# The second block's three norms: the root of each token multiplied after the matmuls instead of before them

## The diff under test

At the three norms x times the norm's weights goes into the matmuls, split as before, without the root. ScalarE makes the high part straight from x (`unrooted_high`), VectorE the low part (`unrooted_low`), for the second and third norm pair by pair in the turns of the units that finish x. The root of each token is copied to `roots`, and VectorE multiplies the results of the matmuls by it as it takes them out of PSUM: the projections, gate and up of the fourth feed-forward, and the last gate. ScalarE's Sigmoid and Silu then read SBUF. Token units on ScalarE take the root as a scale per partition. The sums and the spread of the first and second norm are issued amid the first two units behind the norm; those of the third stay where they were. The constants' loads (`second_loads`) come after the first norm's root.

```diff
+    h3 = [sb(f"b2_h3_{j}", [P, NC, S], F32R, b2) for j in range(2)]
...
+    roots = ssum[:, 1, 0:S]
+    two_roots = ssum[:, 1:2, 0:S].to_broadcast([P, 2, S])
+    UNROOTED = {6: h2, 7: h3, 8: h2}
...
-            feature_phase(f"gu{f}a", h, NC, 2, normed(i, X) if f >= 3 else None)
+            feature_phase(f"gu{f}a", h, NC, 2, normed(i, X) if f >= 3 else None,
+                          root_at(7, (0, 13), (1, 3)) if f == 4 else None)
...
-            feature_phase("w_in_a", h2, NC, 2, normed(6, X))
+            feature_phase("w_in_a", h2, NC, 2, normed(6, X), root_at(6, (1, 0), (1, 6)))
...
-        rstd(sum_in(6), X)
...
-        rstd(sum_in(7), X)
-        ffn(4, 7, h2, hid2)
+        ffn(4, 7, h3, hid2)
...
+        def unrooted_low(i, p):
+
+            h = UNROOTED[i]
+            dve.wait_ge(n_high[X], 4 * i + p + 1)
+            for c in (2 * p, 2 * p + 1):
+                ins = dve.scalar_tensor_tensor(h[1][:, c, :], x[:, c, 0:S], vec(IN2[i], c), h[0][:, c, :].bitcast(F32),
+                                               ALU.mult, ALU.subtract)
+            ins.then_inc(n_low[X], 1)
+
+        def keep_roots(i):
+            root_in(i, X)
+            dve.wait_ge(spread[X], sum_in(i) + 1)
+            dve.tensor_copy(roots, ps_s[:, X, 0:S]).then_inc(roots_kept, 1)
+            dve.wait_ge(roots_kept, i - 5)
...
+            if ph[:3] == "gu4":
+                n = FOURTH[u]
+                dve.wait_ge(unit_done, u + 1)
+                if HALVED[u] >= 2:
+                    dve.wait_ge(half_lo, HALVED[u] - 1)
+                dve.tensor_tensor(gate_tmp[:, j, cs], ps_g[:, 2 * j, cs], roots, ALU.mult).then_inc(rooted, 1)
+                dve.tensor_tensor(prod[:, j, cs], ps_g[:, 2 * j + 1, cs], roots, ALU.mult).then_inc(evac, 1)
+                dve.wait_ge(gate_made, GATED[u] + 1)
+                dve.wait_ge(evac, u + 1)
+                dve.tensor_tensor(prod[:, j, cs], prod[:, j, cs], gate_tmp[:, j, cs], ALU.mult).then_inc(prod_made, 1)
...
+            elif ph in ("w_in_a", "w_in_d") or ph == "w_in_b" and ul == 0:
+                dst = {"w_in_a": qk, "w_in_b": qk[:, 16:18, :], "w_in_d": gates}[ph]
+                dve.wait_ge(unit_done, u + 1)
+                if ph == "w_in_d" and ul == 0:
+                    dve.wait_ge(evac, u)
+                dve.tensor_tensor(dst[:, 2 * ul:2 * ul + 2, :], ps_g[:, 2 * j:2 * j + 2, 0:S], two_roots,
+                                  ALU.mult).then_inc(evac, 1)
+            if ph == "w_out":
+                unrooted_low(7, ul)
+            if ph == "dn4b" and ul % 2:
+                unrooted_low(8, ul // 2)
...
         def ple():
             last = last_of("dn4b")
-            low_half(last + 2, 1)
-            dve.wait_ge(evac, last + 1)
-            between(None, 8, h2)
-            low_ahead(last)
+            low_put_off(last)
+            keep_roots(8)
             turns(phase_units("ple_proj"))
             for u in phase_units("ple_gate"):
                 ul = UNITS[u].ul
                 two = slice(2 * ul, 2 * ul + 2)
 
-                dve.wait_ge(evac, u)
+                dve.wait_ge(unit_done, u + 1)
+                dve.tensor_tensor(gates[:, two, :], own_bank(u), two_roots, ALU.mult).then_inc(evac, 1)
+                dve.wait_ge(gates_made, NC + ul + 1)
...
-        between(5, 6, h2)
+        root_out(5, X)
+        out_mults(5, X, (0, 1))
+        out_adds(5, X, (0, 1))
+        out_mults(5, X, (2, 3))
+        unrooted_low(6, 0)
+        out_adds(5, X, (2,))
+        unrooted_low(6, 1)
+        out_adds(5, X, (3,))
+        unrooted_low(6, 2)
+        unrooted_low(6, 3)
...
-            return UNITS[u].elems > UNITS[u - 2].elems
+            return UNITS[u].elems > UNITS[u - 2].elems or UNITS[u - 2].phase == "ple_proj"
...
+        def unrooted_high(i, p):
+
+            for c in (2 * p, 2 * p + 1):
+                ins = act.activation(UNROOTED[i][0][:, c, :], x[:, c, 0:S], ACT.Copy, scale=vec(IN2[i], c))
+            ins.then_inc(n_high[X], 1)
...
+            if ph == "w_out":
+                act.wait_ge(evac, u + 1)
+                unrooted_high(7, ul)
+                squares(sum_in(7), X, ul, x)
+            if ph == "dn4b" and ul % 2:
+                act.wait_ge(evac, u + 1)
+                unrooted_high(8, ul // 2)
+                squares(sum_in(8), X, ul // 2, x)
...
         def projections():
+            root(sum_in(6), X)
+            second_loads()
             turns(phase_units("w_in_a", "w_in_b"))
...
-        high_half(last_of("dn4b") + 2, 1)
-        between(None, 8, h2)
-        high_ahead(last_of("dn4b"))
+        high_put_off(last_of("dn4b"))
+        root(sum_in(8), X)
         turns(phase_units("ple_proj", "ple_gate"))
```

More of the change, by code:

```diff
@@ L198, in build @@
     h2 = [sb(f"b2_h{j}", [P, NC, S], F32R, b2) for j in range(2)]
-    qk = sb("qk", [P, 18, S], F32, b2)
+    apart2 = ExitStack()
+    qk = sb("qk", [P, 18, S], F32, apart2)
+    apart2.close()
+    h3 = [sb(f"b2_h3_{j}", [P, NC, S], F32R, b2) for j in range(2)]
+    sb("skip2", [P, 2, S], F32, b2)
     gates = sb("gates", [P, 2 * NC, S], F32, b2)
@@ L385, in build @@
     gn_hi, gn_lo = sem("gn_hi"), sem("gn_lo")
+    roots_kept, gates_made, rooted, up_rooted, prod_made = (
+        sem(n) for n in ("roots_kept", "gates_made", "rooted", "up_rooted", "prod_made"))
     flat_made = sem("flat_made")
     angle_step, sines_made = sem("angle_step"), sem("sines_made")
-    br_logits, br_sig, br_turned, br_copied, br_made = (
-        sem(n) for n in ("br_logits", "br_sig", "br_turned", "br_copied", "br_made"))
+    br_logits, br_rooted, br_sig, br_turned, br_copied, br_made = (
+        sem(n) for n in ("br_logits", "br_rooted", "br_sig", "br_turned", "br_copied", "br_made"))
     r_square, r_summed, r_var, r_std, r_rows, r_spread, r_normed = (
@@ L520, in feature_phase, with root_at, beside @@
                              None if beside is None else lambda at, n=n: beside(n, at))
+        def root_at(i, sums_i, spread_i):
+            def beside(n, at):
+                if (n, at) == sums_i:
+                    sums(sum_in(i), X)
+                if (n, at) == spread_i:
+                    spread_out(sum_in(i), X)
+            return beside
         def norms_at(s, o, sums_o, spread_o, i, sums_i, spread_i):
@@ L916, in root_in, with out_mults @@
             root(sum_in(i), s)
-        def out_pairs(o, s, pairs):
+        def out_mults(o, s, pairs):
             for p in pairs:
@@ L923, in out_pairs, with out_adds @@
                 dve.tensor_tensor(slot(p, s), slot(p, s), spread_of(s), ALU.mult).then_inc(o_mult[s], 1)
+        def out_adds(o, s, pairs):
             for p in pairs:
@@ L927, in out_pairs @@
                 dve.tensor_tensor(two, two, slot(p, s), ALU.add).then_inc(o_added[s], 1)
+        def out_pairs(o, s, pairs):
+            out_mults(o, s, pairs)
+            out_adds(o, s, pairs)
         def in_mult(i, s, p):
@@ L933, in in_mult @@
                 dve.wait_ge(n_low[s], 4 * i + p - 1)
[L934 to L941, removed]
+            dve.tensor_tensor(slot(p, s), x[:, 2 * p:2 * p + 2, COLS[s]], spread_of(s),
+                              ALU.mult).then_inc(n_mult[s], 1)
         def in_low(i, s, h, p):
@@ L978, in turn_of @@
             j = u % 2
-            if ph[:2] == "gu":
+            if ph[:3] == "gu4":
[8 more added lines that the diff above has]
+                dve.tensor_tensor(prod[:, j, cs], prod[:, j, cs], gate_tmp[:, j, cs], ALU.mult).then_inc(prod_made, 1)
+            elif ph[:2] == "gu":
                 dve.wait_ge(gate_made, GATED[u] + 1)
@@ L1031, in turns @@
                     low_ahead(u)
+        FOURTH = numbered(phase_units("gu4a", "gu4b"))
         def window(us, codes, o, i, s, hid=None):
@@ L1200, in projections @@
         def projections():
+            keep_roots(6)
             turns(phase_units("w_in_a", "w_in_b"))
@@ L1212, in projections @@
             turn_of(c[1])
+            dve.wait_ge(br_logits, 1)
+            dve.tensor_tensor(gate_t[:], ps_s[0:24, 2, 0:S], roots[0:24], ALU.mult).then_inc(br_rooted, 1)
             low_ahead(c[1])
@@ L1265, in up_phase @@
                 dve.wait_ge(unit_done, u + 1)
+                dve.wait_ge(gates_made, NC)
                 if ul:
@@ L1354, in vector_program @@
         turns(phase_units("w_out"), last_off=True)
-        dve.wait_ge(evac, FIRST["gu4a"])
-        between(None, 7, h2)
         low_put_off(last_of("w_out"))
+        keep_roots(7)
         split_p()
@@ L1484, in turn_of @@
             j = u % 2
-            if ph[:2] == "gu" or ph[:7] == "conv_cu":
+            if ph[:3] == "gu4":
+                act.wait_ge(rooted, FOURTH[u] + 1)
+                act.activation(gate_tmp[:, j, cs], gate_tmp[:, j, cs], ACT.Silu).then_inc(gate_made, 1)
+            elif ph[:2] == "gu" or ph[:7] == "conv_cu":
                 act.wait_ge(unit_done, u + 1)
@@ L1504, in turn_of @@
                                    ACT.Copy).then_inc(evac, 1)
-            elif ph == "ple_gate":
```

(50 more changed lines are left out.)

## What the kernel has to compute

```python
def rms_norm(x, g):
    xf = x.astype(jnp.float32)
    y = xf * lax.rsqrt(jnp.mean(xf * xf, axis=-1, keepdims=True) + NORM_EPS)
    return (y * g.astype(jnp.float32)).astype(x.dtype)
...
        proj = rms_norm(x, g_mix[i]) @ w_in[i]
...
        merged = (jax.nn.sigmoid(gate_a[:, :s]) * (y_nsa @ w_up_nsa[i])
                  + jax.nn.sigmoid(gate_b[:, :s]) * (y_moba @ w_up_moba[i]))
        x = x + merged @ w_out[i]
        gate, up = jnp.split(rms_norm(x, g_ffn[i]) @ w_ffn_in[i], 2, axis=-1)
        x = x + (jax.nn.silu(gate) * up) @ w_ffn_out[i]
        ple_gate = jax.nn.sigmoid(rms_norm(x, g_ple[i]) @ w_ple_gate[i])
        x = x + ple_gate * (p[i] @ w_ple_proj[i])
```

## The kernel as it stood

| what | before |
|---|---|
| device time, median of 3 | 2371.16 us |
| the profiled execution: device time, span | 2368.51 us, 2367.2 us |
| busy: TensorE matmul, VectorE, ScalarE, GpSimd | 2202.6 (93%), 1479.5 (63%), 1062.8 (45%), 120.2 us (5%) |
| w_hi of half a unit, ScalarE L1372, mean | 0.969 us |
| w_lo of half a unit, VectorE L858, mean | 1.124 us |
| product of gate and up, VectorE L983, mean | 0.515 us |
| the weighted multiplication of two chunks, VectorE L939, at 2134.73 | 0.87 us for 2 |
| idle TensorE ahead of a sum over partitions, L462, by GpSimd's additions | 77.7 us in 20 waits |

### One profiled run, no edit

One profiled execution on the slowest core, in us unless ns is written; L12 is line 12 of the kernel. 1 busy time (PEld: TensorE's weight loads), 2 busy tenths in 40 slices (PEclk: granted clock), 3 DMA queues, 4 the chain that ended last, 5 costly groups with the idle time before them and its releaser, 6 DMA issues. The chain is left out here.

```text
span 2367.2 us, 35563 instructions
## 1 busy us (share of the span) xinstructions
PE 2202.6 (93%) x14610; PEld 1967.3 (83%) x14610; DVE 1479.5 (63%) x2461; ACT 1062.8 (45%) x1740; POOL 120.2 (5%) x83
## 2 busy tenths in 40 slices
PE   5999999899899999999999998796997998899998
PEld 3988889898898888889888898576997987489998
DVE  4765775677565677666667755654474455765555
ACT  4622224553663222466222246565444454644444
POOL 1000000200200000020000011000001001000000
PEclk9999999999999999999999999897998898799999
DMA  7555554455444555545556444212564632034553
GB/s 279 179 165 191 193 179 153 152 190 184 136 154 171 182 202 179 165 147 179 164 192 196 159 161 156 71 38 106 179 223 146 217 141 90 1 130 144 195 169 134
DMA packets 70781, 378.21 MB, mean 160 GB/s; under 512 B 7486, under 2 KB 12478, under 8 KB 43994
## 3 DMA queue, kind: packets, MB, share of 16 engines
q1 hardware_dynamic: 67824, 369.91, 45.8%
q10 hardware_dynamic: 2794, 6.02, 0.7%
HBM read 374.85 MB, written 1.05 MB: 159 GB/s over the span
## 5 line engine op out<-in xcount | busy, mean ns | idle before, releaser
L496 PE MATMUL ps_g<-h,w_hi 128*128 128x256 f32 (+1 forms) x4288 | 1001.0, 328 | 14.1 <-DVE h L946 10.0
L858 DVE TENSOR_TENSOR w_lo<-w_raw,w_hi 128x1024 fp32r<-128x1024 f32 (+2 forms) x614 | 689.3, 1124 | 463.2 <-ACT w_hi L1372 462.3
L1372 ACT ACTIVATE w_hi<-w_raw 128x1024 fp32r<-128x1024 f32 (+2 forms) x614 | 592.9, 969 | 626.0 <-PE ps_g L496 516.7
L496 PEld LDWEIGHTS ps_g<-h,w_hi 128*128 128x128 f32 x4288 | 726.0, 192 | 89.9 <-issue 13.6
L496 PE MATMUL ps_g<-h,w_lo 128*128 128x256 f32 (+1 forms) x2144 | 700.8, 327 | 0.0
L496 PE MATMUL ps_g<-hid,w_hi 128*128 128x256 f32 (+1 forms) x2368 | 496.0, 308 | 3.1 <-DVE y L1001 2.1
L496 PEld LDWEIGHTS ps_g<-h,w_lo 128*128 128x128 f32 x2144 | 410.4, 191 | 35.6
L496 PEld LDWEIGHTS ps_g<-hid,w_hi 128*128 128x128 f32 x2368 | 386.5, 192 | 26.5 <-DVE w_lo L858 2.6
L496 PE MATMUL ps_g<-hid,w_lo 128*128 128x256 f32 (+1 forms) x1184 | 363.1, 307 | 0.0
L496 PE MATMUL ps_g<-b_h,w_hi 128*128 128x256 f32 x1504 | 278.0, 288 | 7.8 <-DVE b_h L946 7.5
L496 PEld LDWEIGHTS ps_g<-b_h,w_hi 128*128 128x128 f32 x1504 | 237.6, 194 | 11.2 <-issue 9.9
(11 more groups left out here) (249 smaller groups left out, 1678.4 us busy)
## 6 DMA issues: line engine op xcount, KB each, us to landing
w_raw<-in_gu SPq DMA_DIRECT2D x130, 1024.0 KB, 4.9
mod_raw<-in_w_mod SPq DMA_DIRECT2D x128, 512.0 KB, 3.7
w_raw<-in_conv_cu SPq DMA_DIRECT2D x16, 1024.0 KB, 4.9
w_raw<-in_dn00b SPq DMA_DIRECT2D x16, 768.0 KB, 4.3
w_raw<-in_dn01b SPq DMA_DIRECT2D x16, 768.0 KB, 4.4
w_raw<-in_dn10b SPq DMA_DIRECT2D x16, 768.0 KB, 4.2
w_raw<-in_conv_out SPq DMA_DIRECT2D x8, 1024.0 KB, 4.9
w_raw<-in_w_in_a SPq DMA_DIRECT2D x8, 1024.0 KB, 4.9
```

Source lines behind the costliest of these rows:

```text
L496: mm = pe.matmul(at, w[wp][:, k, m * P:(m + 1) * P], acts[ap][:, k, cs], start=(k == 0 and n == 0 and not (one_bank and m)), stop=(k == kc ...
L858: dve.tensor_tensor(w_lo[u % 2][:, cols], w_raw[u % 2][:, cols], w_hi[u % 2][:, cols].bitcast(F32), ALU.subtract).then_inc(lo_made, 1)
L1372: act.activation(w_hi[u % 2][:, cols], w_raw[u % 2][:, cols], ACT.Copy).then_inc(hi_made, 1)
```

## Forecast, written ahead of the run

The prediction took TensorE to bound the second block, with the three norms as holes in its matmul stream. First norm 10.7 plus second 8.9 minus 2.7 given back made 16.9 us less: 2354.5 us, range 2348 to 2362.

## On the chip

Run time stayed within half a per cent, down by 0.27%.

Timed side by side, 19 runs each, the changed kernel takes 2363.3 us (median; 2354.33 to 2369.97) and the kernel before 2367.53 us (2363.85 to 2374.96). The ratio is 0.9973, 95% interval 0.9961 to 0.9984: by it the kernel is 6.4 us faster, between 3.8 and 9.2 (the two medians alone lie 4.2 us apart). The forecast was 16.9 us less, 2354.5 us, in a range of 2348 to 2362.

What follows compares the result with a forecast made beforehand.

Steps and rivals of the forecast that it cites:

- The start behind the first norm: First norm: the first projection matmul starts about 6 us after the previous sublayer's spread, near 1828.4, 12.2 us less.
- The sums and the spread: First norm: moved into the stream of matmuls, they take 1.05 and 0.46 us where the clock is high; net 10.7.
- 1 us of waits around the moved loads: Second block's constants' loads, moved behind the first norm's root: waits around them give back 1 us.
- I count zero: Third norm: 3.8 us gained, against squares 0.9 us later and a gate weight split of about 2.1 us; counted as zero.
- The 3.8 us counted as gain there: Third norm: the 3.8 us from the spread's end to the gate go.
- The second norm: TensorE's whole 9.1 us wait closes and some 1.3 us of slow matmuls go; minus 1.5, net 8.9 us less.
- The fourth feed-forward: VectorE's two passes of at most 0.5 us per unit counted hidden; slower case: 22 units stall 1 us each, about 2376.
- The tail and the second attention: Given back: a product of 0.7 us at the tail and about 1 us ahead of the second attention.

## Looking back

### Why the prediction was wrong

The kernel became 6.4 us faster, 0.27%, instead of 16.9 us; an outcome within 0.3% had been given a chance of 0.08. The change removes the holes at the first two norms as forecast; the cause of the small gain is that two terms were sized far too small. The loads of the second block's constants, most of which the first hole had hidden, now make weights late and cost 4.9 us behind the first norm instead of 1; and work put ahead of the weight splits around the third norm cost 5.4 us instead of nothing.

- **The start behind the first norm** was forecast 12.2 us earlier and came 11.9 earlier. Right. The sums and the spread were forecast at 1.5 us, by their lengths at high clock; the two units that hold them took 2.6 us more than before, 0.5 in the second, with the spread, and 2.1 in the first, which ends with the sums. Of the 2.1 us 0.7 is a second wait for the new parts of x (7.0 us in two, the longest 6.2), and some is the clock: at half level until 8.0 us behind the first matmul, before until 6.2; in the three traces where it ended after 5.2 to 5.5 us the first unit took 1.1 us less.
- **"1 us of waits around the moved loads"** is the first step that failed: it was 4.9 us. The moved loads were looked at as ScalarE's time and not as traffic. Before, they moved from 1832 to 1847 us, 61% of their bytes before the first projection matmul, and were done when the next weight load began to move; now they fill the DMA engines at about 400 GB/s just when the next weights are loaded, and a weight unit that lands in 5.0 us took 9.5. TensorE waited 3.1 us, and behind the wait the granted clock was at the lower of its two levels (1.2 instead of 2.4 GHz) for 3.4 us, which made up 1.6 of the 4.9. With the loads moved ahead, all else as in the changed kernel, the two late projection units went from 9.0 and 7.3 us to 5.8 and 5.7. With the loads at the same late time but issued by SyncE instead of ScalarE, they took 12.4 and 7.4 us, so a stall doesn't need ScalarE's time. In the changed kernel that time seems to have had a smaller part, since its late load was issued 2 to 3 us later than in two kernels that don't hold ScalarE; no run tests that alone. The Trainium skill, page "DMA: Bandwidth & Descriptors", section "Issuing engines are not separate DMA queues", says that DMAs from the scalar, sync or gpsimd engine run on the same 16 DMA engines and interleave. The trace agrees: beside ScalarE's loads a load of SyncE's took 9.5 us, where 5.0 is the median.
- **"I count zero" for the third norm** is the second step that failed: it cost 5.4 us. Two things were in it. The new parts of x and the squares were put ahead of the second weight split of the same turn, and so into the loop through the two weight buffers, a loop that the sum had no term for: addition, parts, squares, split, load, split, addition took 10.2 us for two units of 8.6, and the lateness grew with each turn. With the split put ahead again the last gate started 3.4 us earlier, and the kernel's ratio went from 0.9973 to 0.996 (their intervals overlap). The weight split ahead of the root had been seen, at 2.1 us; it was mis-sized: before, the root was made while TensorE had the last projection pair, and its spread started 1.5 us behind the sums; now it comes behind both, 5.7 us behind the sums. (1.2 us of that is the clock: the twelve matmuls between took 2.78 us at half clock, and 1.54 before.) With the root alone put first the gate started 3.3 us earlier. The 3.8 us counted as gain there, from the spread's end to the gate, were misread too: the gate's first matmul came 2.4 us behind the spread, at 2337.86, and 3.8 us is where its stream runs unbroken.
- **The second norm** was forecast at 8.9 us, a hole and the half-clock matmuls behind it, less the sums and the spread, and gave 8.8. Right.
- **The fourth feed-forward** was the forecast's way to a slower kernel: a stall of 1 us in each of 22 units. None came; the 22 units take 5.7 to 5.8 us, apart from the two that hold the sums and the spread. VectorE's two extra passes, 0.4 us each, are hidden.
- **The tail and the second attention** were forecast at 0.7 and 1 us and cost 0.8 and 0.6.
- **Not forecast:** 3.0 us came back in the later projection units, where the changed kernel's trace lacks two stretches of half clock that the trace of before has. Without them the traces' sum would be 6.4 us. That is luck as far as the forecast goes.

With the loads early, the weight split ahead and the root first, the ratio to the kernel before was 0.9927 (0.9902 to 0.9953), some 17 us of 2371.73 (11 to 23): about what the forecast had counted on. Part of that agreement is chance: the low clock moves by some us between traces, and the third norm, which the forecast put at zero, is there 1.3 us shorter than before (13.5 us from the last down unit to the gate, against 14.8).

What stays open: why the clock falls in those later projection units in some kernels; how much of the late landing is the shared engines and how much the order of issue; and how the stall divides between the late landing and ScalarE's time, for which there is only an estimate.

### What to carry to other kernels

A hole in the matmuls is also time in which other work runs unseen: before closing one, list the loads that move in it and ask where they will run, and what lands late beside them. When an operation is put into a turn that also feeds the weights, add up the loop through the buffers (free, load, split, free) against the units it covers; a loop that is 1.6 us too long stays hidden for some turns and is paid at the phase's end. A wait that names one engine should be followed to the engine behind it until a DMA or TensorE ends it.

### What was not expected of the hardware

TensorE's granted clock fell to the lower of its two levels (1.2 instead of 2.4 GHz) for about 3.4 us at a time amid the later projection units, with TensorE busy through the stretch by the profile. In the trace of before, one of them:

```profile
1956.00:1959.50 3.50, 3.50 (x17) 3.50 (x18) 2.35 (x6) 0.68 (x2) 0.00 (x0) 0.51 0.71 241
```

Each costs 1.5 us. It stands twice in the trace of before, twice in each of two kernels with early loads and once in the third; it is not there in the four that have the stall in the earlier projection units. Those four have a stretch of low clock at the stall instead, of 3.4 us in two and 6.8 in two. Each is one profiled execution, so this is a pattern in seven traces besides that of before, not a cause.

The second attention, which the experiments don't touch, moves more. From the last projection unit to the output projection it is 111.1 us before and 111.7 in the changed kernel, but 117.2 in two of the others, the ones with the split alone put ahead and with all three edits; the last stretch of half clock there is 30.7 us long instead of 6.8. So single traces are compared here by stretches and not by their whole time.

The DMA engines moved 421 GB/s in a stretch of 5 us, with a share of 1.01. The Trainium skill, page "DMA: Bandwidth & Descriptors", section "Where 436 GB/s comes from", puts the ceiling of the 16 ports at 435.2 GB/s; the trace stays under it.
